# Two-layer encoder on eight cores: values accumulated over K in four spread steps, attention in one PSUM bank, weight sums on DVE

**Profile.** One profiled execution on the slowest core, in us unless ns is written; L12 is line 12 of the kernel. 1 busy time (PEld: TensorE's weight loads), 2 busy tenths in 40 slices (PEclk: granted clock), 3 DMA queues, 4 the chain that ended last, 5 costly groups with the idle time before them and its releaser, 6 DMA issues.

```text
span 973.6 us, 14446 instructions; the slowest of 8 cores (963.6 to 973.6 us)
## 1 busy us (share of the span) xinstructions
PE 857.8 (88%) x5330; PEld 783.7 (80%) x5330; DVE 586.2 (60%) x1141; ACT 509.4 (52%) x1198; POOL 232.7 (24%) x151
## 2 busy tenths in 40 slices
PE   2878989997997997979979979798899979999985
PEld 1677978897997997979979979797888866888764
DVE  3977644655546646656366376566864545466965
ACT  4746455654555564554555645555843436435664
POOL 1624021222422425324224253254000100000000
PEclk9989999999898998998989989999989989999989
DMA  8032630040041221310322213121642542124552
GB/s 276 30 90 85 169 134 22 34 140 24 33 142 54 77 87 33 122 42 34 120 76 77 73 48 123 40 79 42 202 155 87 161 172 66 65 87 138 191 210 89
DMA packets 22125, 95.60 MB, mean 98 GB/s; under 512 B 2532, under 2 KB 2548, under 8 KB 21672
## 3 DMA queue, kind: packets, MB, share of 16 engines
q1 hardware_dynamic: 20304, 87.04, 26.8%
q0 software_dynamic: 1664, 7.36, 2.3%
q10 hardware_dynamic: 88, 0.28, 0.2%
HBM read 94.15 MB, written 0.52 MB: 97 GB/s over the span
## 4 chain that ended last, share of the span: by engine, by line
PE 57%; DVE 23%; ACT 9%; issue 7%; DMA 3%; POOL 0%; ACTq 0%; DVEq 0%; POOLq 0%
PE bank L411 17%; PE bank L412 16%; PE bank L413 16%; DVE w_lo L1336 7%; ACT w_hi L1009 4%; DVE q_lo L1736 3%; ACT p L1021 2%; DMA b_wg<-in_wg 1%; PE bank L843 1%; DVE small L1417 1%; PE bank L836 1%; DVE small L1419 1%; DVE p L1439 1%; DVE qk L1352 1%; DMA gains<-in_gains 1%
## 5 line engine op out<-in xcount | busy, mean ns | idle before, releaser
L1336 DVE TENSOR_TENSOR w_lo<-w_raw,w_hi 128x512 fp32r<-128x512 f32 (+1 forms) x396 | 309.4, 813 | 221.4 <-ACT w_hi L1009 221.0
L706 POOL TENSOR_TENSOR w_raw<-w_raw 128x512 f32<-128x512 f32 x120 | 172.7, 1450 | 418.2 <-DVE w_lo L1336 300.6
L1009 ACT ACTIVATE w_hi<-w_raw 128x512 fp32r<-128x512 f32 (+1 forms) x396 | 237.4, 640 | 50.4 <-POOL w_raw L706 24.0
L411 PE MATMUL bank<-t_hi,w_hi 128*128 128x256 f32 x480 | 145.3, 303 | 55.7 <-DVE qk L1352 40.2
L411 PE MATMUL bank<-w_hi,h_hi 128*128 128x384 f32 (+1 forms) x392 | 145.9, 372 | 9.1 <-DVE w_lo L1336 6.0
L411 PEld LDWEIGHTS bank<-t_hi,w_hi 128*128 128x128 f32 x480 | 95.6, 199 | 61.7 <-DVE qk L1352 43.0
L412 PE MATMUL bank<-w_lo,h_hi 128*128 128x384 f32 (+1 forms) x392 | 140.8, 359 | 0.0
L413 PE MATMUL bank<-w_hi,h_lo 128*128 128x384 f32 (+1 forms) x392 | 140.4, 358 | 0.0
L413 PE MATMUL bank<-t_hi,w_lo 128*128 128x256 f32 x480 | 139.8, 291 | 0.0
L412 PE MATMUL bank<-t_lo,w_hi 128*128 128x256 f32 x480 | 139.7, 291 | 0.0
L411 PE MATMUL bank<-h_hi,w_hi 128*128 128x256 f32 (+1 forms) x400 | 126.1, 315 | 15.0 <-DVE h_lo L1401 8.9
(11 more groups left out here) (299 smaller groups left out, 1338.7 us busy)
## 6 DMA issues: line engine op xcount, KB each, us to landing
w_raw<-in_weights SPq DMA_DIRECT2D x83, 512.0 KB, 4.7
w_raw<-in_weights SPq DMA_DIRECT2D x52, 768.0 KB, 5.1
y<-in_xT SPq DMA_DIRECT2D x4, 512.0 KB, 7.5
y<-in_mT POOLq DMA_DIRECT2D x2, 1024.0 KB, 8.6
x<-in_xN POOLq DMA_DIRECT2D x4, 512.0 KB, 8.6
bias<-in_bias POOLq DMA_DIRECT2D x1, 1024.0 KB, 13.7
b_later<-in_later POOLq DMA_DIRECT2D x1, 576.0 KB, 5.3
b_masks<-in_masks POOLq DMA_DIRECT2D x1, 512.0 KB, 6.3
```

Source lines behind the costliest of these rows:

```text
L411: pe.matmul(out, a[0], b[0], start=first, stop=False, skip_group_check=True)
L706: pool.tensor_tensor(out, a, b, op).then_inc(sum_done, 1)
L1009: act.activation(w_hi[:, PART_PLACE[k]:PART_PLACE[k] + PART_SIZE[k]], raw_part(k), ACT.Copy).then_inc(hi_done, 1)
L1336: dve.tensor_tensor(w_lo[:, c], raw_part(k), w_hi[:, c].bitcast(F32), ALU.subtract).then_inc(lo_done, 1)
```

**Starting point.**

| what | value |
| --- | --- |
| median of 3 runs | 973.16 us (971.76 to 973.78) |
| the profiled execution's own time | 975.45 us |
| its span on the slowest core | 973.6 us |
| spans of the eight cores | 963.6 to 973.6 us |
| PE busy | 857.8 us (88%) |
| DVE busy | 586.2 us (60%) |
| ACT busy | 509.4 us (52%) |
| POOL busy | 232.7 us (24%) |
| chain that ended last | PE 57%, DVE 23%, ACT 9%, issue 7%, DMA 3% |

**Task.**

```python
def layer_a(x, mem, ln_g, w_in, mem_ln_g, w_mem, w_out):
    h = rms_norm(x, ln_g)
    z = h @ w_in                       # 512 x 1024 @ 1024 x 11264, float32
    n_qkv = 3 * len(DIL_GROUPS) * DIL_WIDTH
    qkv = z[..., :n_qkv]               # q, k, v of 3 dilation groups x 8 heads x 128
    q_mem = z[..., n_qkv:n_qkv + MEM_WIDTH]
    gate = z[..., n_qkv + MEM_WIDTH:]
    y_mix = dilated_mixer(qkv)         # windowed attention per group, joined by a softmax over groups
    y_mem = memory_attention(q_mem, rms_norm(mem, mem_ln_g), w_mem)
    y = jnp.concatenate([y_mix, y_mem], axis=-1) * jax.nn.silu(gate)
    return x + y @ w_out
...
def trunk(x, mem, ...):
    x = layer_a(...)
    x = layer_b(...)                   # gated linear attention in place of the dilated mixer
    return rms_norm(x, lnf)
```

**Patch.** Three things are changed. First, a value step now covers 256 of the 1024 rows of K for all four token tiles, in banks 2 to 5, which stay open from the head's first value step to its last; the four steps stand at turns 2, 7, 12 and 17 of the 21 products (11, 13, 15 and 17 for head 0), and ScalarE copies the four banks out after the last one, one at each of the turns 17 to 20. Second, S and T join PV in bank 6, and their turns move. Third, the sums of weight blocks are issued on DVE, each just ahead of a `w_lo` part, up to four parts before it is needed; GpSimd keeps only the halving of `bias`, once a head.

```diff
+SUM_AHEAD = 4
+VALUE_TURNS, FIRST_VALUE_TURNS = (2, 7, 12, 17), (11, 13, 15, 17)
 def join_turns(e):
-    return (5, 6, 7) if e < DIL_HEADS - 1 else (9, 10, 11)
+    return (7, 8, 9) if e < DIL_HEADS - 1 else (6, 7, 8)
 def attention_turns(e):
-    scores, turned, product = ((1, 2, 3, 4), (11, 12, 13, 14), 16) if e < DIL_HEADS - 1 else ((5, 6, 7, 8), (14, 15, 16), None)
+    scores, turned, product = ((1, 3, 5, 6), (13, 14, 15, 16), 18) if e < DIL_HEADS - 1 else ((1, 2, 3, 4), (10, 11, 12), None)
...
+def kept_values(step):
+
+    late = 7 * step[2] + step[3] - VALUE_TURNS[-1] if step[0] == "qk" else -1
+    return (step[1], late) if late >= 0 else None
...
-            values = [("v", h, r) for r in range(NT)]
+            values = dict(zip(VALUE_TURNS if h else FIRST_VALUE_TURNS, [("v", h, s) for s in range(NT)]))
...
     if kind in ("S", "T"):
-        return [(2 if kind == "S" else 4) + step[2] % 2]
+        return [6]
+    if kind == "v":
+        return [2, 3, 4, 5]
...
             for h in range(DIL_HEADS):
-                for g in range(NG):
-                    sum_weights("qk", h, g)
                 if h == 1:
                     pool.wait_ge(bias_in, 16)
                 if h >= 1:
-                    pool.wait_ge(neg_done, NT * h)
+                    moved(pool, ("S", h - 1, NT - 1))
...
                 elif kind == "v":
-                    tok = step[2] * P
-                    for key in slots_of(step):
-                        for k, w in zip(slot_source(key)[1], weights(key)):
-                            mm = three(pe, z[:, 0:VW], [a[:, k, tok:tok + P] for a in h], w, k == 0, k == KC - 1)
+                    of = split_part(parts_of(step)[0])
+                    for i in range(2):
+                        k = 2 * step[2] + i
+                        for r, b in enumerate(banks_of(first_of(step))):
+                            mm = three(pe, bank[b][:, 0:VW], [a[:, k, r * P:(r + 1) * P] for a in h], [a[:, i, :] for a in of],
+                                       k == 0, k == KC - 1)
...
+                elif step[0] == "qk" and step[1] > 0 and step[2:] == (0, A11):
+
+                    act.wait_ge(q12_done, 2 * step[1])
                 take(step, out, bs[0], width=HALF)
...
+            def keep_values(hd, r):
+
+                after(act, ("v", hd, NT - 1))
+                b, home = banks_of(("v", hd, 0))[r], v[hd % 2]
+                act.activation(home[:, r, HD:], bank[b][:, HD:VW], ACT.Copy)
+                for w in range(NT):
+                    x = act.activation(home[QW * r:QW * (r + 1), w, 0:HD], bank[b][QW * w:QW * (w + 1), 0:HD], ACT.Copy)
+                x.then_inc(free[b], 1)
...
-                if turn_of(step) is not None and turn_of(step)[1] == (0 if kind == "v" else NT):
-                    if kind == "v" or step[1:] == (LATE, A11):
-                        move_queries(turn_of(step)[0], 2)
+                if turn_of(step) is not None and turn_of(step)[1] == 0:
+                    move_queries(turn_of(step)[0], 2)
...
+            sums = [item for item in RAW_ITEMS if isinstance(item, tuple)]
+            def sum_weights(n):
+                (*key, product) = sums[n]
...
+                need(dve, lo_done, RAW_AFTER[sums[n]])
+                if product in (DIFF, CROSS):
+                    dve.wait_ge(sum_done, n)
+                dve.tensor_tensor(out, a, b, op).then_inc(sum_done, 1)
+
+            def sum_ahead(k):
+
+                while summed[0] < len(sums):
+                    item = sums[summed[0]]
+                    slots = [SLOT_AT[(*item[:-1], c)] for c in range(2)]
+                    if PART_AT[item] > k + SUM_AHEAD or max(RAW_AFTER[item], *(RAW_AFTER[j] for j in slots)) > k:
+                        break
+                    sum_weights(summed[0])
+                    summed[0] += 1
...
             def lows(parts):
                 for k in parts:
                     if k >= 4:
+                        sum_ahead(k)
                         low(k)
```

More of the change, by code:

```diff
@@ L111, in turn_of @@
 def turn_of(step):
-    if step[0] == "v" and step[1] > 0:
-        return step[1] - 1, step[2]
     if step[0] == "qk" and step[1] > 0:
-        return step[1] - 1, NT + 7 * step[2] + step[3]
+        return step[1] - 1, 7 * step[2] + step[3]
     if step[0] == "gate" and step[1] >= LATE:
-        return DIL_HEADS - 1, NT + 7 * (step[1] - LATE) + step[2]
+        return DIL_HEADS - 1, 7 * (step[1] - LATE) + step[2]
     return None
+def kept_values(step):
+    late = 7 * step[2] + step[3] - VALUE_TURNS[-1] if step[0] == "qk" else -1
+    return (step[1], late) if late >= 0 else None
 def joins(step, what, later=0):
@@ L142, in program_steps @@
             products = [p for g in range(NG) for p in unit("qk", h, g)]
-            values = [("v", h, r) for r in range(NT)]
+            values = dict(zip(VALUE_TURNS if h else FIRST_VALUE_TURNS, [("v", h, s) for s in range(NT)]))
         else:
-            products, values = unit("gate", 2) + unit("gate", 3), []
-        for i, piece in enumerate(values + products, NT - len(values)):
+            products, values = unit("gate", 2) + unit("gate", 3), {}
+        for i, product in enumerate(products):
             if h == 0:
[L148 to L152, removed]
+                steps += [("MPV", (i - 4) // 2)] if 4 <= i <= 10 and i % 2 == 0 else []
+                steps += [("MT", i - 2)] if 2 <= i <= 9 else []
+                steps += [("MS", i)] if i <= 7 else []
             else:
                 steps += [(kind, h - 1, *rest) for kind, *rest in attention_turns(h - 1).get(i, [])]
-            steps += [piece]
+            steps += [values[i]] if i in values else []
+            steps += [product]
     steps += [("T", DIL_HEADS - 1, NT - 1), ("PV", DIL_HEADS - 1)]
@@ L181, in slots_of @@
     if kind == "v":
-        return [("v", step[1], i) for i in range(2)]
+        return [step]
     if kind == "gates":
@@ L191, in parts_of @@
         return [step]
+    if step[0] == "v":
+        return [(step, 0)]
     return [(key, i) for key in slots_of(step) for i in range(slot_rows(key) // part_rows(key))]
@@ L219, in slot_source @@
     if kind == "v":
-        return "a_win", range(KC // 2 * key[2], KC // 2 * (key[2] + 1)), [((3 * g + 2) * DIL_W + key[1] * HD, HD) for g in range(NG)]
+        return "a_win", range(2 * key[2], 2 * key[2] + 2), [((3 * g + 2) * DIL_W + key[1] * HD, HD) for g in range(NG)]
     if kind in ("km", "kmB"):
@@ L335, in first_banks @@
             pos += step[-1] == 6
-        elif step[0] in ("gate_col", "km", "v"):
+        elif step[0] in ("gate_col", "km"):
             out[step] = turn[pos % 3]
@@ L352, in banks_of @@
         return [Z_BANK[step]]
-    if kind in CHUNKED and step[-1] > 0:
+    if kind in (*CHUNKED, "v") and step[-1] > 0:
         return []
@@ L718, in _ @@
                 if h >= 1:
-                    pool.wait_ge(neg_done, NT * h)
+                    moved(pool, ("S", h - 1, NT - 1))
                     need(pool, bias_next, h - 1)
                     pool.tensor_scalar(bias[:], bias[:], 0.5, None, ALU.mult).then_inc(bias_next, 1)
-            for u in range(2, len(GATE_UNITS)):
-                sum_weights("gate", u)
             after(pool, ("gate", len(GATE_UNITS) - 1, 6))
@@ L845, in _ @@
                     hd = step[1]
-                    moved(pe, ("T", hd, NT - 2))
+                    moved(pe, ("v", hd, 0))
                     moved(pe, ("T", hd, NT - 1))
@@ L1158, in _ @@
                         take(step, (vm if kind == "vm" else vmb)[:, t, :], b)
[L1159 to L1165, removed]
                 elif kind == "T":
@@ L1307, in _ @@
                     exp_scores(*STEPS[n - 1][1:])
+                if kept_values(step) is not None:
+                    keep_values(*kept_values(step))
                 if joins(step, WEIGHTS) is not None:
@@ L1336, in low, with place @@
                 dve.tensor_tensor(w_lo[:, c], raw_part(k), w_hi[:, c].bitcast(F32), ALU.subtract).then_inc(lo_done, 1)
+            sums = [item for item in RAW_ITEMS if isinstance(item, tuple)]
+            def sum_weights(n):
+                (*key, product) = sums[n]
+                def place(at):
+                    return w_raw[:, at:at + QUARTER]
+                slots = [SLOT_AT[(*key, c)] for c in range(2)]
+                if product == SUM21:
+                    for j in slots:
+                        dve.wait_ge(raw_in[j % LANES], 16 * (j // LANES + 1))
+                a11, a12, a21, a22 = (place(RAW_PLACE[j] + i * QUARTER) for j in slots for i in range(2))
+                x, diff, cross, fall = (place(RAW_PLACE[(*key, p)]) for p in SUMS)
+                out, a, b, op = {SUM21: (x, a21, a22, ALU.add), DIFF: (diff, x, a11, ALU.subtract),
+                                 CROSS: (cross, a12, diff, ALU.subtract), FALL: (fall, a11, a21, ALU.subtract)}[product]
+                need(dve, lo_done, RAW_AFTER[sums[n]])
+                if product in (DIFF, CROSS):
```

(6 more changed lines are left out.)

**After the run.** The kernel needs nearly the same time, 0.28% more.

The changed kernel takes 975.78 us (median of 20 runs, 971.92 to 1028.5) against 973.46 us for the kernel before (20 runs beside them). The ratio is 1.0028, with a 95% interval of 1.0015 to 1.0041: slightly slower, where 941 us was forecast. One note for the experiments: of most kernels some executions are longer, with the cores of one half of the chip at a lower granted clock; the ratios leave them out, and as the profiled execution of the kernel with values in a place of their own was one (cores 4 to 7 at 0.86 to 0.89), its rows are those of core 1.

The account below looks back on a forecast made before the run. TensorE was taken to bound layer A's heads, with its matmul work unchanged and only idle time removable. A gain of 56 us less 16 and 8 us of new waits left 32 us, so about 941 us, range 922 to 964 us.

Parts of the forecast that it names:

- the 32 us forecast: Whole kernel: net gain of 56 us over seven heads, less 16 us and 8 us of new waits.
- VectorE was to stay hidden: Heads: VectorE, busy only about 60%, gains 96 sums, its subtractions get shorter, and it still does not hold up TensorE.
- The strongest way to the other side: Raw ring: second blocks fetched behind the previous unit's last split; TensorE starved 4 us at 24 units; near 985 us.
- The removal of 8 us a head: Layer A heads: TensorE's idle time behind product additions and lower-clock stretch go, about 8 us each, 56 us over seven.
- the lower clock behind it: After TensorE's restart: matmuls start 0.21 us apart until about 313.4 us, then 0.12 us; costs roughly 2.5 us.
- The waits given back: Heads: new waits return part of the gain, 16 us at head ends and about 8 us for transposes.
- The wait for the moved queries: Head end: 3.4 us of ScalarE work before next scores, against one 1.44 us product; about 2 us a head, 16 us.
- The transposes in one bank: Attention: transposes sharing one bank may each wait for a copy of 0.6 us, in all about 8 us.

**Why the prediction was wrong.**

The forecast was 941 us (922 to 964) and a gain with a chance of 0.86. The kernel took 975.78 us, 1.0028 of the kernel before.

**The main cause.** Spreading the value steps put their raw weight blocks between the units' blocks in one ring of 6144 columns. There the second block of each unit can be fetched only when the unit before is wholly split, with no part or one left before the unit needs it. VectorE, which has just done that last split, comes at once to a sum on the block and stands up to 5.5 us; behind it in its queue stands the score reduction that frees bank 6, and TensorE waits for that. With the value blocks in 768 columns of their own the kernel took 0.9551 (0.9534 to 0.9569) of the kernel before; the control with all side edits but one shared ring took 1.0033 (1.0013 to 1.0054). Both leave out the bias of three of the four tiles to make room, and the control, within 0.1% of the changed kernel, shows that this makes no difference to the time. So sharing the ring, and with it the late fetch, costs 4.8%, about 47 us, and without it there is a gain of about 44 us, more than the 32 us forecast. TensorE's listed waits between 230 and 700 us account for about 30 of these 47 us (the three longest add up to 54.1 us in the changed kernel and to 24.5 us with the separate place); the rest was not split up, but the granted clock from 290 to 680 us was 0.98 with the separate place and 0.96 without (core 1).

**The step that failed: VectorE was to stay hidden.** The prediction gave VectorE 96 more sums for the heads and expected TensorE not to notice. By its load this was right: it was busy 594.0 us, 8 us more than before. What failed was the overlap. I weighed only how busy it was (about 60%), and not what its next instruction would stand for; the wait of TensorE behind VectorE's waits for weights stood at nothing in the sum, and measured 28.9 us for the score reduction and 11.4 us for the k additions. The strongest way to the other side in the prediction named this very mechanism, fetches behind the last split and VectorE starving TensorE, at 4 us for each of 24 units and 985 us in the end; all ways to a slower kernel together got a chance of 0.11. Its size was too large (40.3 us in 20 waits), its mechanism was the one that came. The placement of the blocks can be read from the program without running it, and shows that at most one part lies between release and need; that reading was left out.

**The removal of 8 us a head.** The prediction put TensorE's wait of 5.6 us down to VectorE standing behind the slow chain of four sums on GpSimd, and reckoned 8 us a head with the lower clock behind it. The size came about, with early fetches: in the kernel with the separate value place a head took 58.9 or 60.5 us, against 64.7 to 65.2 us before, 5.3 us less on average, while new waits of 3.1 us a head (13.8 and 8.0 us in seven heads) are in it. The reason given was not right in the main. In the kernel before VectorE did not stand there; it worked from 298.08 to 307.82 us with one gap of 0.20 us, though some of its operations took longer while GpSimd summed. With the four sums on VectorE and the values still four in a row the wait stayed at 5.3 us, and the kernel took 1.0238 of the kernel before. What TensorE waits for is the work that VectorE piles up while it is held between value steps, about 12 us in one piece. Spreading the values is not enough by itself: with them spread and the sums on GpSimd, TensorE still waited 26.1 us in seven for the product additions. That the size agreed although the reason did not is in part luck.

**Both halves together.** With the spreading and one bank but the sums on GpSimd the kernel took 1.033; with the sums alone moved, 1.0238; with all changes 1.0028. So neither half gains alone in the shared ring. Where fetches are late, sums on VectorE (0.7 against 1.45 us each) win back the 3% that the new order costs with them on GpSimd. The spreading with early fetches and sums on GpSimd was not run.

**The waits given back.** The wait for the moved queries was forecast at about 2 us a head, 16 us in all, and measured at 1.97 us (13.8 us in seven). The transposes in one bank were forecast at 8 us; in the changed kernel no wait for their copies is listed between 230 and 700 us. The scores in one bank were left out of the sum: they cost 8.0 us with early fetches (8.3 us when one bank was the only edit), and 28.9 us with late ones.

**A gain not foreseen.** On core 1 the kernel after is 6.4 us behind at the last head's PV product (703.0 against 696.6 us), and yet ends 2.9 us earlier, since all that follows takes 267.7 us in place of 277.0. The kernel with the separate value place has 278.7 us there, and its control with one shared ring 269.2 us. These two differ only in the places of blocks in the ring, so the places make about 9 us of the stretch behind the heads; which block it is was not traced. The separate place has its own gain in front of the heads: its PV product of head 0 starts at 246.51 us, against 255.70 us before, which the forecast of 32 us did not count.

On the fetch itself the Trainium skill, page "SBUF — State Buffer", section "The DMA setup-cost knee", gives 2 us plus the bytes at 436 GB/s; for 512 KB that is an estimate of 3.2 us. The profile has 4.4 us from issue to landing as the median of such fetches, so the measured one is the longer and is the one to plan with.

**What to carry to other kernels.**

When work is reordered over a ring buffer, write down for every block after which use its fetch is released and which instruction first wants it, on whichever engine, and compare the distance with the measured time to land (here 4.4 to 5 us): with at most one part between, VectorE stood up to 5.5 us here, and with 9 or more not at all. Moving work to an engine with idle time is safe only if the moved instruction's inputs are there when its turn comes, since everything behind it in the queue waits with it. And where two buffers of different rhythm share one ring, try them apart first: 768 columns for the value blocks were worth 4.8% here, in a kernel that left out the bias of three tiles to have room for them.

**What the runs showed of the hardware.**

A VectorE operation that starts while GpSimd works on SBUF can be held, up to one moment within GpSimd's instruction, and the next one then runs at its usual pace. In the kernel after, GpSimd halves `bias` once a head. Two of these operations, and the first `w_lo` operation that started during each:

```profile
296.17 5.37 POOL L704 TENSOR_SCALAR bias<-bias 128x2048 f32<-128x2048 f32 x1 [60.39 <-DVE small L1592]
...
563.57 5.37 POOL L704 TENSOR_SCALAR bias<-bias 128x2048 f32<-128x2048 f32 x1 [63.85 <-DVE small L1592]
```

```profile
297.83 2.52 DVE L1323 TENSOR_TENSOR w_lo<-w_raw,w_hi 128x512 fp32r<-128x512 f32 x1 [1.75 <-ACT w_hi L990]
...
566.64 1.10 DVE L1323 TENSOR_TENSOR w_lo<-w_raw,w_hi 128x512 fp32r<-128x512 f32 x1 [3.16 <-ACT w_hi L990]
```

The first started 1.66 us behind GpSimd and took 2.52 us, the second started 3.07 us behind it and took 1.10 us; both ended 4.2 us behind GpSimd's start. Alone such an operation takes about 0.65 us (two took 1.30 us at 279.05 us). The second `w_lo` operation behind 297.83 us ended at 300.95 us, so it took about 0.6 us, still within GpSimd's 5.37 us. The Trainium skill, page "SBUF — State Buffer", section "Who interferes with whom", says that a VectorE instruction with two SBUF inputs contends with a GpSimd instruction that reads SBUF; the trace agrees that there is contention. The section also calls the port an exclusive lock; the trace agrees that the first operation is held and not slowed, though it is let go before GpSimd's record ends, and such records are rough. The same operation, a sum of two 128x512 blocks, takes 0.69 us on VectorE and about 1.5 us on GpSimd (6.17 us for four).
